# RWKV chunk inverses: the two coarse levels as 32x32 tile products of the needed blocks, in a hybrid decoder step on eight cores

**Profile.** The page is one execution under the profiler, slowest core; times in us unless marked ns, Lnnn a source line. Parts: engine busy times, 40 slices in busy tenths (PEclk is TensorE's granted clock), DMA queues, the critical chain, the costliest instruction groups (busy, mean ns, idle before and its releaser), DMA issues. The chain is left out here.

```text
span 1574.1 us, 31352 instructions; the slowest of 8 cores (1528.0 to 1574.1 us)
## 1 busy us (share of the span) xinstructions
PE 1344.8 (85%) x12742; PEld 976.2 (62%) x12742; DVE 775.4 (49%) x1497; ACT 552.7 (35%) x1094; POOL 455.2 (29%) x754
## 2 busy tenths in 40 slices
PE   4899999889889996997499749588999999898868
PEld 3545445789557675764266525466777778777754
DVE  3555562422564352876266435335656667664231
ACT  4444324011110011674245315144545455544110
POOL 2100002676654652120000040005353535443100
PEclk9999888779999998999699959599999999999979
DMA  8111110454222246443625051145344433433330
GB/s 222 47 27 31 31 45 9 122 157 146 80 89 88 87 123 189 115 137 94 145 52 123 12 174 56 40 132 132 63 101 119 95 73 87 106 76 81 98 113 28
DMA packets 226984, 147.44 MB, mean 94 GB/s; under 512 B 135685, under 2 KB 210282, under 8 KB 225431
## 3 DMA queue, kind: packets, MB, share of 16 engines
q1 hardware_dynamic: 223176, 136.44, 32.5%
q0 software_dynamic: 3296, 7.58, 1.6%
q10 hardware_dynamic: 370, 1.42, 0.3%
HBM read 108.70 MB, written 36.70 MB: 92 GB/s over the span
## 5 line engine op out<-in xcount | busy, mean ns | idle before, releaser
L414 PE MATMUL z_acc<-hT,z_wg 128*128 128x424 f32 (+1 forms) x464 | 184.7, 561 | 5.4 <-DVE z_xa L651 5.4
L414 PEld LDWEIGHTS z_acc<-hT,z_wg 128*128 128x128 f32 x464 | 94.5, 206 | 90.2 <-issue 90.2
L2712 PE MATMUL r_M<-h_own,mw 128*128 128x264 f32 x384 | 110.5, 432 | 5.6 <-issue 2.8
L606 PE MATMUL z_acc<-pw_wz,z_wg 128*128 128x176 f32 (+2 forms) x352 | 83.0, 389 | 8.3 <-POOL z_wg L703 7.3
L2712 PEld LDWEIGHTS r_M<-h_own,mw 128*128 128x128 f32 x384 | 75.3, 209 | 22.6 <-issue 5.0
L606 PE MATMUL z_acc<-hT,z_wg 128*128 128x176 f32 (+2 forms) x352 | 82.1, 389 | 2.8 <-DVE z_st L1172 2.8
L2649 POOL TENSOR_TENSOR r_fine_xt<-r_fine_xt,r_fine_p 64x14 f32<-64x14 f32 (+6 forms) x224 | 78.8, 352 | 17.6
L606 PE MATMUL z_acc<-hT,pw_wukv 128*128 128x176 f32 (+2 forms) x352 | 82.8, 391 | 0.0
L1647 PE MATMUL a_S<-a_kh,a_qh 97*128 97x512 f32 (+1 forms) x128 | 69.3, 629 | 14.9 <-DMA a_kh<-kT 14.9
L2647 POOL TENSOR_TENSOR r_fine_p<-r_fine_xt,r_fine_g 64x14 f32<-64x14 f32 (+6 forms) x224 | 76.3, 341 | 17.5
L2644 POOL TENSOR_TENSOR r_fine_xt<-r_fine_g,r_fine_id 64x256 f32<-64x256 f32 x16 | 12.9, 806 | 225.0 <-DMA r_fine_g<-fine_g_d 225.0
(11 more groups left out here) (609 smaller groups left out, 3018.2 us busy)
## 6 DMA issues: line engine op xcount, KB each, us to landing
z_wg<-in_w_in SPq DMA_DIRECT2D x22, 1024.0 KB, 6.5
mw<-in_w_in SPq DMA_DIRECT2D x12, 1024.0 KB, 6.8
ra<-zT SPq DMA_DIRECT2D x32, 256.5 KB, 4.0
kT<-p_qkT SPq DMA_DIRECT2D x16, 384.0 KB, 3.6
a_kh<-kT SPq DMA_DIRECT2D x7, 768.0 KB, 6.4
z_wg<-in_w_in SPq DMA_DIRECT2D x9, 512.0 KB, 5.3
v_d<-p_vb SPq DMA_DIRECT2D x16, 256.0 KB, 3.4
a_vh<-v_d SPq DMA_DIRECT2D x8, 512.0 KB, 9.6
```

The costliest lines, as they stand in the source:

```text
L414: last = nc.tensor.matmul(acc[c][:, 0:tn], wt[:, u, k], hT[:, k, t0:t0 + tn], start=(k == 0), stop=(k == KD - 1))
L606: last = mm(acc[x % 5][:, 0:h], lhs[:, q], rhs[:, q, 0:h], start=(q == 0), stop=(q == HK - 1))
L2712: last = mm(M[:, 0:GTOK], weights[:, k], h[:, k], start=(k == 0), stop=(k == KD - 1))
```

**Old kernel.**

| | us |
|---|---|
| median of 3 runs | 1550.42 (1545.91 to 1550.5) |
| the profiled execution's span, slowest core | 1574.1 |
| spans of its eight cores | 1528.0 to 1574.1 |
| TensorE busy (matmul) | 1344.8 (85%) |
| TensorE busy (weight loads, beside the matmuls) | 976.2 (62%) |
| VectorE, ScalarE, GpSimd busy | 775.4, 552.7, 455.2 |

**Computes.**

```python
    def step(S, inp):
        r_t, w_t, k_t, v_t, kk_t, b_t = inp
        sa = jnp.einsum('bhij,bhj->bhi', S, kk_t)
        S = (S * w_t[:, :, None, :] - sa[..., None] * b_t[:, :, None, :]
             + v_t[..., None] * k_t[:, :, None, :])
        return S, jnp.einsum('bhij,bhj->bhi', S, r_t)

    tm = lambda t: jnp.moveaxis(t, 1, 0)
    S_T, o = lax.scan(step, S0.astype(F32),
                      (tm(rf), tm(heads(decay)), tm(kf), tm(vf), tm(kk), tm(kk * a_h)))
```

**Modification.** The products of the coarse levels are split into 32x32 blocks. At the first coarse level each 64x64 product becomes two products of its diagonal 32x32 blocks (four tiles of the array in turn, twice as many products); at the second it becomes one 32x32 product, of the off-diagonal block that is new. The very first step keeps whole 64x64 products at the first level. At the second level ScalarE's copy of `Y` and VectorE's masked copy into `Xt` take half of the columns. The other products (`key_products`, `inverse_products`, the chain) stay as they were.

```diff
+        QB = C // 2
+        quarter = lambda cc, i: slice(cc * C + i * QB, cc * C + (i + 1) * QB)
+        side = [slice(0, QB), slice(QB, C)]
+        ALL = [(HALF[cc], slice(0, C), HALF[cc], slice(0, C)) for cc in range(2)]
+        WITHIN = [(quarter(cc, i), side[i], quarter(cc, i), side[i]) for cc in range(2) for i in range(2)]
+        TO_SECOND = [(quarter(cc, 0), side[1], quarter(cc, 1), side[0]) for cc in range(2)]
+        TO_FIRST = [(quarter(cc, 1), side[0], quarter(cc, 0), side[1]) for cc in range(2)]
...
+                def blocks(bank, lhs, rhs, tiles):
+
+                    for b in range(NBK):
+                        for rows, m, to, cols in tiles:
+                            last = mm(bank[to, b * C + cols.start:b * C + cols.stop], lhs(b)[rows, m], rhs(b)[rows, cols], start=True, stop=True)
+                    return last
...
-                        diagonal(Y0[:, h * HB:(h + 1) * HB], lambda b: GM[:, n % 3, h, b, 0], lambda b: X[:, u, h, b]).then_inc(inv_pe[h].sem, 1)
+                        blocks(Y0[:, h * HB:(h + 1) * HB], lambda b: GM[:, n % 3, h, b, 0], lambda b: X[:, u, h, b],
+                               TO_SECOND if level > FINE else WITHIN if n else ALL).then_inc(inv_pe[h].sem, 1)
...
-                        diagonal(of(G[0], h), lambda b: Xt[:, u, h, b], lambda b: Y[:, h, b]).then_inc(inv_pe[h].sem, 1)
+                        blocks(of(G[0], h), lambda b: Xt[:, u, h, b], lambda b: Y[:, h, b], WITHIN if n else ALL).then_inc(inv_pe[h].sem, 1)
                     for h in range(2):
-                        diagonal(of(G[1] if level < LEVELS - 1 else Y0, h), lambda b: Y[:, h, b], lambda b: Xt[:, u, h, b]).then_inc(inv_pe[h].sem, 1)
+                        blocks(of(G[1] if level < LEVELS - 1 else Y0, h), lambda b: Y[:, h, b], lambda b: Xt[:, u, h, b],
+                               TO_FIRST if level > FINE else WITHIN if n else ALL).then_inc(inv_pe[h].sem, 1)
...
-                    f(Y[:].rearrange("p h b c -> p (h b c)"), Y0[:], ACT.Copy).then_inc(inv_a.sem, 1)
+                    cols = slice(0, C if level == FINE else QB)
+                    f(Y[:, :, :, cols], Y0[:].rearrange("p (h b c) -> p h b c", h=2, b=NBK)[:, :, :, cols], ACT.Copy).then_inc(inv_a.sem, 1)
...
-                        cp(Xt[:, u, h], m_(level, 1), wide((G[1], Y0)[level - FINE][:, h * HB:(h + 1) * HB])).then_inc(inv_v[h].sem, 1)
+                        cols = slice(0 if level == FINE else QB, C)
+                        cp(Xt[:, u, h][:, :, cols], m_(level, 1)[:, :, cols],
+                           wide((G[1], Y0)[level - FINE][:, h * HB:(h + 1) * HB])[:, :, cols]).then_inc(inv_v[h].sem, 1)
```

**Predicted.** TensorE was taken as the bound. Per step, 0.8 us less at the second level and 0.5 at the first, against 0.4 for tile changes, net 0.9 in 15 steps, some 13 us: 1538 us, range 1525 to 1552.

**After the run.** The kernel now needs 0.84% more time.

The kernel got slower: a median of 1561.59 us (1556.37 to 1568.66, 4 runs) against 1550.42 us (1545.91 to 1550.5, 3 runs) for the kernel before. The ratio is 1.0084, with a 95% interval of 1.0049 to 1.0119; the medians alone give 1.0072. The prediction was 1538 us.

A forecast was written before the change was run, and what follows sets the result against it.

The forecast's parts named there:

- TensorE sets the pace: RWKV stage: TensorE busy 96.4 of 100 us, so what the inverse's products lose or gain goes almost one to one into time.
- The size of the gain in the groups: Coarse groups, each step: second level 0.8 us less, first level 0.5 less, tile changes 0.4 more; net 0.9 us less.
- the forecast of 0.65: Each of two second-level groups a step: estimated 0.65 us, between 0.51 and 0.8, as work halves at the same record count.
- The tile changes: Four places a step, each with one more change of tile size at 0.1 us with its refill: 0.4 us more.
- the wait for the fine inverses: From the grams to the next step's first product, 11.4 us in six places; should not take the gain back.
- The way to the other side: Small records cost fixed 20 ns or more; three doubled groups 3.8 us or more, not 3.1: 1556 us; slower chance 0.11.
- The short copies: Shorter copies on ScalarE and VectorE count only where TensorE waits for them, which is seldom.

**Why the prediction was wrong.**

The forecast was 1538 us, faster by 0.8%; the kernel took 1561.59 us, slower by 0.84% (0.49% to 1.19%). Below, stalls are TensorE's gaps of over 0.3 us inside the groups of coarse products, the loop is the time from the first to the last right-hand coarse product, and figures in us are means over the eight cores.

**The main cause** is that TensorE ran out of instructions. The first coarse level now has 64 records (two for each product) in each of three groups a step, 9 ns apart, where it had 32 some 32 ns apart, and the instructions come in packets of 16 KB over the same DMA engines as the data. With the change TensorE stood still inside the coarse groups for 20.2 us a core, against 0.7 before; the 68 stalls of over 1 us ended a median of 1.4 us after a 16 KB instruction packet had landed, eight of ten within 1.3 to 1.6 us. With the second level alone in blocks, at the old record count, stalls were 0.3 us and the kernel was faster, 0.9939 of before; with the first level alone they were 18.0 us and it was slower, 1.0054; with the whole change but half as many blocks in each first-level group they were 2.0 us; and with as many records on 64x64 tiles, 30 ns apart, they were 2.1 us.

- **The step that failed** is that TensorE sets the pace, busy 96.4 of 100 us, and so what the products lose in its queue goes almost one to one into the time. That took the queue to be always full: the sum had no term for TensorE standing still in the doubled groups. The runs showed 19.5 us more of stalls in its place, and 26.5 us more at half clock, which cost 13.2 us by an estimate of half of that time. For the work itself the step held: these two would have made the loop 32.7 us longer, and it grew by 9.4 us, so the products gave some 23.3 us back by this estimate.
- **The size of the gain in the groups** (0.9 us a step) was too small. By the same estimate it was some 1.55 us a step over 15 steps: at full clock the three doubled groups take 0.69 us each, tile change included, where they were put at some 0.87 before it, and the two second-level ones 0.63, near the forecast of 0.65, where the groups before took 0.98 to 1.04.
- **The tile changes**, put at 0.1 us each, were about right where a row shows one by itself: 0.26 us instead of 0.16 from the start of four 64x64 records to the group behind them.
- **The clock** was not in the sum. TensorE was at half clock, 1.2 GHz, for 52.4 us of the loop against 25.9. Of it 32 us followed directly on a stall of over 1 us inside a coarse group, 0.9 us before the change. One stall of 3.22 us was followed by 10.2 us at half clock. With the loads of the projection weights cut, 9.7 us less of stalls came with 16.9 us less at half clock. So the stalls cost more than their own length.
- **Where the DMA engines come in**: the prediction had looked at them only for the inverses on their way back. With the loads of the projection weights cut to an eighth and a quarter, stalls fell to 10.5 us and the loop from 404.9 to 388.8 us, in one run. Of the 26 stalls of over 2 us four were left; most of the shorter ones stayed.
- **That the wait for the fine inverses would not take the gain back** held: 12.1 us in five places, against 11.4 in six.
- **The way to the other side** named in the prediction, a fixed cost of 20 ns a record, came near the measured time (1556 us) by luck, as its reason does not hold: short records on four tiles came 9 ns apart.
- **The short copies** on ScalarE and VectorE play no part that shows.

The Trainium skill, Runtime: NRT & Kernel Launch, section "Instruction fetch mechanics", says that each engine's sequencer refills its instruction memory by DMA in blocks of 16 KiB, 256 instructions, and that the cost of a block's boundary is "mostly hidden". The trace agrees on the blocks: 2,880 more matmuls and weight loads are 11.25 blocks, and the instruction queue moved 114 packets instead of 103. On the cost the trace of the kernel before agrees, with 0.7 us of stalls inside the coarse groups, and that of the kernel after does not, with 20.2 us.

What stays open: why moving long products into the middle of the burst did not help (20.6 us of stalls); why the two levels alone, at 0.9939 and 1.0054, do not add up to the 1.0084 of both, which had 13 us more at half clock than the first level alone, on another chip; and why the kernel with first-level products cut by columns on 64x64 tiles was at half clock for 44.3 us with only 2.1 us of stalls. That the stalls are waits for instructions rests on their end behind the packets and on the runs; when a packet is asked for does not show.

**What to carry to other kernels.**

Before cutting products into more, shorter ones, count the instructions against time: the two left-hand groups of the first level are 128 records in about 1.2 us, with their weight loads 256 instructions, a whole packet of 16 KB, and in the kernel after such packets never started less than 3.3 us apart. Cut where the number of instructions stays the same (the second level here, 0.6% gained) and leave whole what would need more of them in a burst (the first level here: 18.0 of the 20.2 us of stalls). Large loads beside such a burst made it worse here, and an idle stretch of TensorE may be paid a second time in its clock.

**What the runs showed that was not expected.**

- A float32 record on 32x32 tiles, four tiles in turn, took 9 ns from start to start; on two 64x64 tiles 32 ns at 64 columns, 30 ns at 32 columns and 54 ns at 128. The Trainium skill, TensorEngine Tiling (Array Packing), section "Instruction Overhead", says that a matmul of one column has the latency of one of 60; the 30 and 32 ns agree in kind, and the 9 ns, with four tiles in turn, do not test it.
- A long "issue" before TensorE in the middle of a group without any wait came with the end some 1.4 us behind an instruction packet's landing, and the page's share of the instruction queue, 0.5%, gives no hint of it.
- The starts of two instruction packets were 3.3 us apart at the least in the kernel after, and 3.6 us before.
